# Expert rows stored already weighted, added to the residual inside the gather DMAs, and the last expert's tokens finished in its own slots

## Chip, cores and metric

The kernel runs on one core of one Trainium2 chip. The metric is the device time of one launch in microseconds (us). A core has TensorE (PE, matrix products), VectorE (DVE), ScalarE (ACT), GpSimd (POOL) and SyncE (SP). DMAs are issued from SP, ACT and POOL and move data between DRAM and the on-chip memory; those whose rows are picked by a list of indices are issued by POOL.

## The reference

One layer of a hybrid decoder on 1024 tokens of 1024 float32 values: a mixer (recurrent branch and attention) that is added to the residual, then a mixture of experts that is added too, then a last RMSNorm. Only the part behind the mixer matters here:

```
v = rms_norm(x, g_ffn)
# each token picks 1 of 4 groups and 2 of the 8 experts in it, with weights w0, w1
hb = silu(v[tok] @ w1[e]) * (v[tok] @ w3[e])        # 1024 -> 512
y  = hb @ w2[e]                                      # 512 -> 1024
out[tok] += y * w                                    # two experts per token
x = x + out
return rms_norm(x, g_final)
```

There are 32 experts with three matrices of 2 MB each, 2048 pairs of token and expert, some 64 per expert.

## The kernel before, in words

Three stages run one after the other: projections, mixer, and routing with experts. The change touches the last one, `route_experts`, which is `route` (in `rest`) followed by `experts`.

**Routing.** For each of the 8 tiles of 128 tokens PE ends the mixer's output projection, DVE adds it into `x2` (the residual, kept on chip as 8 tiles of 128x1024, in the profile's rows the tile `x`), ACT and DVE make the normed rows, and ACT stores them to `xn_d`. Small DVE steps choose the experts, PE counts ranks and builds `slots_i` (for each expert the tokens of its 96 slots), and DVE makes the weights `wgt`. POOL then gathers the rows of experts 0 and 1.

**Experts.** `BLK = 96` slots per expert, 32 experts, one after the other. Expert j has 6 pieces of weights of 1 MB (gate, up, down, two halves each), loaded by SP into 12 slots `e_raw`. Each piece is split into a high part `e_h` (ACT, L2031) and a low part `e_l` (DVE, L2037), so that PE can form three products per piece (L2053 for gate and up, L2066 for down). `hidden` (L2180) makes silu(gate) x up on DVE, `rows_out` (L2195) copies the result from `ps_y` to `e_y` on ACT, and `rows_store` (L2199) stores it to `y_d`, one row per slot, unweighted. The rows of expert j + 2 are gathered (L2121) while expert j is computed. A piece's load is issued when the slot that it overwrites is free (`load_piece`, L2021).

In the first six experts DVE also does small index work between its pieces: `surplus`, `places`, `destinations`, `blocks`, `row_order` (behind expert 4: each token's two rows of `y_d` in order of place, `EARLY` and `LATER`) and `shares` (behind expert 5: the weights that go with them). If an expert had more than 96 tokens, more blocks would follow in `beyond`. With these inputs there are none (the profile has 32 stores to `y_d`), so `beyond` is skipped.

**The end.** POOL waits for expert 30's store, then gathers the `EARLY` rows of all 8 token tiles into `cb_near` (L2272), and DVE adds each, times its share, into `x2` (L2455). POOL then waits for expert 31's store and gathers the `LATER` rows into `cb_far`. Per tile there follow: DVE adds (L2455), ACT squares with a row sum (L2392) and takes the root (L2394), DVE takes the reciprocal (L2467) and multiplies by it and by `g_final` (L2471), SP stores the tile (L2249).

Of the kernel before, what the change touches and what calls it, by code (L numbers as in the profile page):

```python
# [35 lines left out]
P = 128  # L36
D = 1024
# [71 lines left out]
class Kernel:  # L109
    def __init__(self, nc, ins, out):  # L110
# [13 lines left out]
        self.slots_d = dram("slots_d", (SLOTS + BLK, 1), I32)  # L124
# [1477 lines left out]
    def project_first(self):  # L1602
# [15 lines left out]
        self.e_idx = [high.put(f"e_idx{b}", [BLK, 1], I32) for b in range(2)]  # L1618
        tok = self.tok = high.put("rt_tok", [P, NT], I32)
        self.rows_of = high.put("rows_of", [P, 3, NT], I32)  # L1620
        self.share = high.put("share", [P, 3, NT])
# [23 lines left out]
        prod, before_t = put("rt_prod", [P, NT, NE]), put("rt_before_t", [P, NT + 1, NE])  # L1645
        e_base = self.e_base = put("rt_ebase", [P, NT, NE])
# [26 lines left out]
        def sync(sp):  # L1673
# [11 lines left out]
            sp.dma_start(k_.slots_d.rearrange("(p n) a -> p (n a)", p=BLK), zeros[:, :]).then_inc(filled, 16)  # L1685
            sp.wait_ge(filled, 16)
# [80 lines left out]
        def rest():  # L1767
# [7 lines left out]
            to_exp, exped = sem("rt_to_exp"), sem("rt_exped")  # L1775

            def sync(sp):
# [25 lines left out]
            def tensor(pe):  # L1803
# [60 lines left out]
                slots(3)  # L1864

# [25 lines left out]
            def vector(dve):  # L1891
# [120 lines left out]
    def load_piece(self, eng, piece, kind, half, e, first=False):  # L2012
        j, b, m = piece
        if not first:
# [7 lines left out]
            .then_inc(self.e_in[slot], 16)  # L2022

# [45 lines left out]
    def experts(self):  # L2069
# [16 lines left out]
        swapped, kept, here, one, two, row = (order.put(f"ls_{n}", [P, NT]) for n in ("swapped", "kept", "here", "one", "two", "row"))  # L2086
# [3 lines left out]
        total, mean, rstd, power = (final.put(f"cb_{n}", [P, NT]) for n in ("total", "mean", "rstd", "power"))  # L2090
        small = final.put("cb_small", [P, 1])
        over = {"near": Map(nc, self.work_start, self.high), "far": Map(nc, self.act_start + 4 * NT * D, self.raw_end)}
        near, far = ([over[n].put(f"cb_{n}{t}", [P, D]) for t in range(NT)] for n in ("near", "far"))
        EARLY, LATER, SURPLUS = range(3)
# [6 lines left out]
        g_in, const, surplus_ready, near_added, surplus_added, added, squared, rooted, powered, normed, out_stored = (  # L2101
            sem("cb_" + n) for n in ("g", "const", "surplus_ready", "near_added", "surplus", "added", "squared", "rooted", "powered", "normed", "stored"))
        ROOT = D ** -0.5

# [7 lines left out]
        def gather(pool, j, b, slots, t=None):  # L2112
            if type(j) is not int or j >= 2:
                pool.wait_ge(x_mm, j - 1)
            if t is not None:

                pool.wait_ge(gathered[1 - b], 16 * ((j + 1) // 2))
                pool.wait_ge(idx_in[b], 16 * (t // 2 + 1))
                load_slots(pool, j + 1, 1 - b)
                slots = idx[b][:, 0:1]  # L2120
# [3 lines left out]
        def load_slots(pool, j, b):  # L2124
            pool.dma_start(idx[b][:, :], k_.slots_d[bass.ds(BLK * j, BLK), :]).then_inc(idx_in[b], 16)
# [50 lines left out]
        def hidden(dve, j, up_piece):  # L2176
# [3 lines left out]
            dve.tensor_tensor(hid[:, :], silu[:, :], ps_u, ALU.mult).then_inc(hid_out, 1)  # L2180
# [43 lines left out]
        def sync(sp):  # L2224
# [8 lines left out]
            for m, kind, half, e in k_.loads_of(0):  # L2233
                k_.load_piece(sp, (0, 0, m), kind, half, e, True)
# [11 lines left out]
            beyond(sp, other, before=lambda: sp.wait_ge(near_added, NT))  # L2246
            for t in range(NT):
                sp.wait_ge(normed, t + 1)
                sp.dma_start(k_.out[t * P:(t + 1) * P, :], far[t][:, :]).then_inc(out_stored, 16)  # L2249
            sp.wait_ge(out_stored, 16 * NT)  # L2250

        def gpsimd(pool):

            for j in range(2, NE):
                gather(pool, j, j % 2, k_.slots_i[0:BLK, j:j + 1])
            pool.wait_ge(dest_out, 2)
# [339 lines left out]
```

## Time and profile before

| | us |
|---|---|
| median of 3 runs (1738.04 to 1739.92) | 1738.9 |
| time of the profiled execution | 1735.9 |
| its span | 1734.2 |
| last product of expert 31 ends | 1694.85 |
| last store of the output is issued | 1730.4 |

The span is the part of the execution in which instructions ran; every time below is counted from its start. PE is busy for 94% of it. The page's fourth part, the chain of work that ended last, says which work the end was waiting for; the windows say how fast the DMAs moved data meanwhile.

### The profile page before, as it was taken

What the parts mean: (1) busy time and instruction counts of PE and PEld (TensorE: products, weight loads), DVE (VectorE), ACT (ScalarE), POOL (GpSimd) and SP (SyncE); (2) the same over time, 40 slices, a digit from 0 to 9 for tenths busy, and PEclk for the clock granted to TensorE, in tenths of its full rate; (3) what the DMA queues carried; (4) which work ended last, traced back from release to release, by engine and by line L of the source; (5) the groups of instructions that cost most, each with busy time, mean ns of one, the idle gap of its engine ahead of it and who ended that gap; (6) DMA issues with size and microseconds to landing.
All of it is one profiled execution on the core that took longest, in us unless ns stands there. A gap on an engine that the chain in (4) does not pass through costs nothing. (4 is left out here: it accounts for less than half of the span.)

```text
span 1734.2 us, 22943 instructions
## 1 busy us (share of the span) xinstructions
PE 1638.7 (94%) x8288; PEld 1311.6 (76%) x8288; DVE 1240.2 (72%) x1505; ACT 897.0 (52%) x1038; POOL 130.0 (7%) x180
## 2 busy tenths in 40 slices
PE   6999999999999999999989999699999999999990
PEld 6888888888888898778878898566677777777760
DVE  6877776666349882277764426799988888888886
ACT  6333343334236751166641112377777878777773
POOL 1000000000011100022200000100000000000003
PEclk9999999999999999999999999799999999999995
DMA  5354453334244442577762411699999999999988
GB/s 172 86 178 151 158 174 106 103 106 131 98 150 145 137 132 102 205 247 241 241 204 97 148 63 61 217 387 398 397 391 396 392 398 391 398 393 395 397 317 298
DMA packets 187095, 398.97 MB, mean 230 GB/s; under 512 B 16576, under 2 KB 96592, under 8 KB 186000
## 3 DMA queue, kind: packets, MB, share of 16 engines
q1 hardware_dynamic: 172464, 336.96, 53.9%
q0 software_dynamic: 8384, 29.63, 5.6%
q10 hardware_dynamic: 6176, 31.46, 4.8%
q8 instruction: 42, 0.69, 0.2%
q14 instruction: 29, 0.24, 0.0%
HBM read 326.35 MB, written 71.65 MB: 229 GB/s over the span
## 5 line engine op out<-in xcount | busy, mean ns | idle before, releaser
L2037 DVE TENSOR_TENSOR e_l<-e_raw,e_h 128x2048 fp32r<-128x2048 f32 x192 | 439.1, 2290 | 64.2 <-ACT e_h L2031 63.4
L2031 ACT ACTIVATE e_h<-e_raw 128x2048 fp32r<-128x2048 f32 x192 | 367.9, 1917 | 86.0 <-PE ps L2066 46.8
L2053 PE MATMUL ps<-e_h,e_xth 128*96 128x512 f32 x512 | 205.2, 401 | 5.0 <-DVE e_l L2037 3.0
L2053 PE MATMUL ps<-e_h,e_xtl 128*96 128x512 f32 x512 | 202.7, 396 | 0.0
L2053 PE MATMUL ps<-e_l,e_xth 128*96 128x512 f32 x512 | 202.0, 394 | 0.0
L823 DVE TENSOR_TENSOR wn_stl<-wn_stl,ps 128x512 f32<-128x512 f32 x140 | 95.9, 685 | 55.3 <-PE ps L771 48.2
L223 PE MATMUL ps<-uh,w_h 128*128 128x512 f32 x384 | 122.0, 392 | 6.0 <-DVE ul L1340 3.0
L223 PE MATMUL ps<-uh,w_l 128*128 128x512 f32 x384 | 121.5, 391 | 0.0
L223 PE MATMUL ps<-ul,w_h 128*128 128x512 f32 x384 | 121.3, 391 | 0.0
L2053 PEld LDWEIGHTS ps<-e_h,e_xth 128*96 128x96 f32 x512 | 83.0, 162 | 45.1 <-issue 7.3
L2053 PEld LDWEIGHTS ps<-e_h,e_xtl 128*96 128x96 f32 x512 | 83.1, 162 | 36.2
L2053 PEld LDWEIGHTS ps<-e_l,e_xth 128*96 128x96 f32 x512 | 83.4, 163 | 32.1
L795 ACT ACTIVATE wn_stl<-wn_stl 128x512 f32<-128x512 f32 x48 | 30.4, 633 | 132.3 <-DVE wn_stl L823 132.3
L223 PEld LDWEIGHTS ps<-uh,w_h 128*128 128x128 f32 x384 | 72.4, 189 | 22.3 <-DVE ul L1340 3.8
L2066 PE MATMUL ps<-e_h,e_hth 128*96 128x512 f32 x256 | 81.9, 401 | 2.1 <-DVE e_htl L2190 2.1
L223 PEld LDWEIGHTS ps<-ul,w_h 128*128 128x128 f32 x384 | 72.4, 189 | 15.1
L223 PEld LDWEIGHTS ps<-uh,w_l 128*128 128x128 f32 x384 | 72.4, 189 | 15.2
L2066 PE MATMUL ps<-e_l,e_hth 128*96 128x512 f32 x256 | 79.8, 392 | 0.0
L2066 PE MATMUL ps<-e_h,e_htl 128*96 128x512 f32 x256 | 79.7, 392 | 0.0
L201 ACT ACTIVATE w_h<-w_raw 128x2048 fp32r<-128x2048 f32 x18 | 34.4, 1911 | 83.4 <-DMA w_raw<-w_lru_out 45.2
L2121 POOL DMA_INDIRECT e_xg<-xn_d,slots_i x30 | 42.0, 1400 | 469.5 <-PE ps L2132 469.5
L233 PE MATMUL ps<-w_h,uh 128*128 128x256 f32 x256 | 73.6, 287 | 2.1 <-issue 2.1
(695 smaller groups left out, 3648.2 us busy)
## 6 DMA issues: line engine op xcount, KB each, us to landing
e_raw<-w_exp_gate SPq DMA_DIRECT2D x64, 1024.0 KB, 20.9
e_raw<-w_exp_up SPq DMA_DIRECT2D x64, 1024.0 KB, 21.0
e_raw<-w_exp_down SPq DMA_DIRECT2D x64, 1024.0 KB, 21.1
wn_raw<-w_in SPq DMA_DIRECT2D x40, 512.0 KB, 4.8
at_qk<-qk_d ACTq DMA_DIRECT2D x6, 2048.0 KB, 9.1
y_d<-e_y ACTq DMA_DIRECT2D x32, 384.0 KB, 6.4
y_d<-zeros POOLq DMA_DIRECT2D x22, 384.0 KB, 4.5
w_raw<-w_in SPq DMA_DIRECT2D x8, 1024.0 KB, 5.4
```

The lines of the kernel that those rows point to most:

```text
L201: act.activation(self.w_h[s][:, :, :], self.w_raw[s][:, :, :], ACT.Copy).then_inc(self.w_hi[s], 1)
L223: mm = pe.matmul(ps[:, h * HALF:(h + 1) * HALF], w[:, k, :], u[:, k, h * HALF:(h + 1) * HALF], start=first, stop=last)
L233: mm = pe.matmul(ps, u[:, k, rows], w[s][:, k, :], start=first, stop=last)
L795: act.activation(result, result, ACT.Gelu_apprx_tanh if HALVED[n][0] == "G" else ACT.Sigmoid).then_inc(final, 1)
L823: dve.tensor_tensor(out, part, bank(n, name), ALU.add).then_inc(added, 1)
L2031: act.activation(self.e_h[m % SPLIT][:, :, :], self.e_raw[slot][:, :, :], ACT.Copy).then_inc(self.e_hi[m % SPLIT], 1)
L2037: dve.tensor_tensor(self.e_l[slot][:, :, :], self.e_raw[slot][:, :, :], self.e_h[m % SPLIT][:, :, :].bitcast(F32), ALU.subtract).then_inc( ...
L2053: mm = pe.matmul(ps, x[:, k, :], w[:, k, :], start=first and first_piece, stop=last and last_piece)
L2066: mm = pe.matmul(ps[:, c * HALF:(c + 1) * HALF], x[:, at, :], w[:, 2 * k + c, :], start=first, stop=last)
L2121: pool.indirect_dma_start(out=xg[b][:, :], out_offset=None, in_=k_.xn_d, in_offset=bass.IndirectOffsetOnAxis(ap=slots, axis=0)).then_inc(g ...
```

## The change

- **Weights early.** Sixteen small products at the end of routing put each slot's weight where the slot is (`slot_w`, in the memory of `rt_prod`), and `hidden` multiplies by it, so that `y_d` holds weighted rows.
- **Adds in the DMA.** `EARLY` and `LATER` rows are gathered straight into `x2` with an add in the DMA; `cb_near` stays as scratch for the squares, and DVE's 16 adds are gone. `EARLY` now covers experts 0 to 29 and starts when the first down piece of expert 31 has landed; `LATER` covers experts up to 30 and no longer waits for expert 31. A row that lies beyond is replaced by the last slot of the last covered expert, which is empty and so zero.
- **The last expert in its slots.** `x2` is also stored to `x2_d` during routing. In expert 16's and 17's time POOL gathers the residual of expert 31's 96 tokens into `cb_last_x` and looks up their other row; that row is added at the end by an adding gather, and DVE adds `ps_y` directly. These 96 rows are normed like a ninth tile and scattered to the output.
- **Output.** Tiles 0 to 5 are stored whole by SP; tiles 6 and 7 are scattered by POOL without the rows that belong to expert 31, and the 96 rows come last. The order of finishing is 0 to 5, the 96 rows, 6, 7.
- ACT takes expert 30's rows out of PSUM and stores them ahead of the split of expert 31's first down piece.

```diff
@@ rest (routing)
+                def keep(t):
+                    sp.wait_ge(rows_added, t + 1)
+                    sp.dma_start(k_.x2_d[t * P:(t + 1) * P, :], k_.x2[:, t, :]).then_inc(x2_stored, 16)
+                for t in range(NT - 1):
+                    keep(t)
                 sp.wait_ge(rows_mm, NT)
                 for m in range(4):
                     k_.load_piece(sp, (0, 0, m), ("gate", "up")[m // 2], m % 2, 0, True)
+                keep(NT - 1)
...
+                pe.wait_ge(spread, 2)
+                for s in range(2):
+                    for t in range(NT):
+                        mm = pe.matmul(ps_w, at_rank[s][:, t, :], at_expert[s][:, t, :],
+                                       start=(s, t) == (0, 0), stop=(s, t) == (1, NT - 1))
+                mm.then_inc(weigh_mm, 1)
...
+                for s in range(2):
+                    dve.tensor_tensor(at_expert[s][:, :, :], oh[s][:, :, :],
+                                      k_.wgt[:, s, :].unsqueeze(2).to_broadcast([P, NT, NE]), ALU.mult).then_inc(spread, 1)
@@ hidden
-            dve.tensor_tensor(hid[:, :], silu[:, :], ps_u, ALU.mult).then_inc(hid_out, 1)
+            weight = k_.slot_w[0:BLK, 0, bass.ds(j, 1)] if weight is None else weight
+            dve.scalar_tensor_tensor(out=hid[:, :], in0=silu[:, :], scalar=weight, in1=ps_u, op0=ALU.mult, op1=ALU.mult)\
+                .then_inc(hid_out, 1)
@@ gpsimd
+            def indexed(to, of, index, done, add=False):
+                pool.indirect_dma_start(out=to, out_offset=None, in_=of, in_offset=bass.IndirectOffsetOnAxis(ap=index, axis=0),
+                                        **({"compute_op": ALU.add} if add else {})).then_inc(done, 16)
+            def add_rows(which, t, done):
+                upto = {EARLY: LAST - BLK, LATER: LAST}.get(which, SLOTS)
+                indexed(k_.x2[:, t, :], k_.y_d[0:upto, :], k_.rows_of[:, which, t:t + 1], done, add=True)
...
+                if j == NE // 2:
+                    pool.wait_ge(ordered, 7)
+                    pool.dma_start(k_.front_d.rearrange("(p t) a -> p (t a)", p=P), k_.rows_of[:, FRONT, :]).then_inc(last_in, 16)
+                    pool.wait_ge(k_.x2_stored, 16 * NT)
+                    indexed(last_x[:, :], k_.x2_d, k_.slots_i[0:BLK, NE - 1:NE], last_in)
...
-            pool.wait_ge(ordered, 3)
-            pool.wait_ge(y_stored[0], 16 * (NE // 2))
+            k_.piece_in(pool, (NE - 1, 1, 4))
+            pool.wait_ge(y_stored[0], 16 * (NE // 2 - 1))
             pool.wait_ge(y_stored[1], 16 * (NE // 2 - 1))
             for t in range(NT):
-                rows(EARLY, t, near, near_in)
...
+                add_rows(EARLY, t, near_in[t])
+            pool.wait_ge(y_stored[0], 16 * (NE // 2))
+            pool.wait_ge(last_in, 48)
+            for t in range(NT):
+                pool.wait_ge(near_in[t], 16)
+                add_rows(LATER, t, far_in[t])
+                if t == 1:
+                    indexed(last_x[:, :], k_.y_d[0:LAST, :], last_front[:, 0:1], last_in, add=True)
+            for t in range(PLAIN, NT):
+                scatter(t, k_.rows_of[:, TO, t:t + 1])
+            pool.wait_ge(out_stored, 16 * PLAIN)
+            scatter(NT, last_to[:, 0:1])
@@ scalar, from the last expert on
+            rows_out(act, j - 1, 0, (j, b, 1))
+            rows_store(act, j - 1, 0)
             k_.piece_hi(act, (j, b, 4))
-            rows_out(act, j - 1, 0, (j, b, 1))
             act_silu(act, j, (j, b, -1))
-            rows_store(act, j - 1, 0)
             k_.piece_hi(act, (j, b, 5))
             h_high(act, j, (j, b, 1))
-            rows_out(act, j, 1, (j, b, 5))
-            rows_store(act, j, 1)
...
+            for at, e in enumerate(ENDING):
+                if e < NT:
+                    act.wait_ge(far_in[e], 16)
+                else:
+                    act.wait_ge(last_added, 1)
+                squares(e, at + 1)
@@ vector, the end
+            for at, e in enumerate(ENDING):
+                if ENDING[min(at + 1, NT)] == NT:
+                    k_.piece_done(dve, (NE - 1, 1, 5))
+                    dve.wait_ge(last_in, 64)
+                    dve.tensor_tensor(last_x[:, :], last_x[:, :], ps_y[:, :], ALU.add).then_inc(last_added, 1)
+                finish(e, at + 1)
```

`finish` is the reciprocal and the last multiplication of before (L2467, L2471); `squares` is L2392 and L2394. `shares` is replaced by `endings`, which makes the index lists for the scatters and the last expert.

On POOL at the end, the order before was 8 gathers into `cb_near` (the first two are shown), then behind the wait for expert 31's store 8 into `cb_far`:

```order
L2267 MEMSET cb_power_10034 128x8
L2268 MEMSET cb_small_10035 128x1
L2272 DMA cb_near0_10036<-y_d,rows_of_5357 128x1024
L2272 DMA cb_near1_10037<-y_d,rows_of_5357 128x1024
...
L2300 TENSOR_TENSOR cb_total_10031<-cb_power_10034 128x8
L2272 DMA cb_far0_10044<-y_d,rows_of_5357 128x1024
```

In the changed kernel the same place of POOL reads as follows; the destination of all 16 is the residual `x2` itself:

```order
L2339 MEMSET cb_small 128x1
L2306 DMA x_5346<-y_d,rows_of 128x1024 x10
L2306 DMA cb_last_x<-y_d,cb_last_front 96x1024
L2306 DMA x_5346<-y_d,rows_of 128x1024 x6
L2357 DMA out<-cb_far_10050,rows_of 1024x1024
L2357 DMA out<-cb_far_10051,rows_of 1024x1024
L2357 DMA out<-e_y_10015,cb_last_to 1024x1024
```

17 adding gathers now stand in one row, and three scatters of the output stand behind them on the same queue.

On DVE behind expert 5, `shares` stood before (`ls_` names are scratch of 128x8, `share` its result):

```order
L2399 TENSOR_TENSOR ls_one_10026<-ls_kept_10024,wgt_56 128x8
L2399 TENSOR_TENSOR ls_two_10027<-ls_swapped_10023,wgt_56 128x8
L2399 TENSOR_TENSOR share_5358<-ls_one_10026,ls_two_10027 128x8
...
L2399 TENSOR_TENSOR share_5358<-share_5358,ls_one_10026 128x8
L2452 COPY share_5358<-ls_one_10026 128x8
```

Its 9 operations are replaced by the 16 of `endings` at the same place:

```order
L2535 CAST ls_row_10024<-rows_of_5357 128x8
L2536 TENSOR_SCALAR ls_row_10024<-ls_row_10024 128x8
L2537 CAST ls_one_10023<-rt_tok_5356 128x8
L2487 TENSOR_TENSOR ls_row_10024<-ls_row_10024,ls_one_10023 128x8
L2539 CAST rows_of_5357<-ls_row_10024 128x8
...
L2547 TENSOR_TENSOR cb_last_at_10033<-cb_last_at_10033,cb_last_to_10032 96x1
L2549 COPY cb_tok_w_10031<-rt_tok_5356 128x8
...
L2551 CAST cb_last_to_10032<-ls_one_10023 96x1
```

At the end DVE now has, instead of adds between the last multiplications, only these pairs and one add for the last expert:

```order
L2556 RECIPROCAL cb_rstd_10028<-cb_rstd_10028 128x1
L2558 SCALAR_TENSOR_TENSOR cb_far4_10048<-x2_5346,cb_rstd_10028,cb_g_10026 128x1024
L2603 TENSOR_TENSOR cb_last_x_10035<-cb_last_x_10035,ps3 96x1024
L2556 RECIPROCAL cb_rstd_10028<-cb_rstd_10028 128x1
L2558 SCALAR_TENSOR_TENSOR cb_far5_10049<-x2_5346,cb_rstd_10028,cb_g_10026 128x1024
L2556 RECIPROCAL cb_rstd_10028<-cb_rstd_10028 96x1
L2558 SCALAR_TENSOR_TENSOR e_y0_10015<-cb_last_x_10035,cb_rstd_10028,cb_g_10026 96x1024
```

The 16 adds of L2455 are gone from this queue.

## Rows read from the trace of the kernel before

**Rows 1.** Windows of the expert stage: engines' busy us, granted clock, DMA share, GB/s.

```profile
core 0: us, PE busy (x) PEld busy (x) DVE busy (x) ACT busy (x) POOL busy (x), PEclk, DMA share, GB/s
1160.00:1678.00 518.00, 515.60 (x2445) 363.56 (x2444) 461.54 (x296) 406.21 (x292) 39.52 (x30) 1.00 1.03 396
1680.00:1686.00 6.00, 5.57 (x25) 3.56 (x23) 4.21 (x3) 5.21 (x4) 0.00 (x0) 1.00 0.25 78
```

**Rows 2.** The chain that ended last, at the end: start, us, what.

```profile
1689.08 5.77 PE ps L2066 x24
1694.87 1.03 ACT e_y L2195
1695.92 6.68 DMA y_d<-e_y
...
1706.37 5.10 DMA cb_far<-y_d,rows_of
...
1729.07 1.28 DVE cb_far L2471
```

**Rows 3.** POOL's timeline at the end: start, us, instruction, idle before.

```profile
1686.76 2.67 POOL L2272 DMA_INDIRECT cb_near<-y_d,rows_of  x1 [59.26 <-DMA y_d<-e_y]
1697.97 1.03 POOL L2272 DMA_INDIRECT cb_near<-y_d,rows_of  x1 [0.30 <-issue]
1715.23 0.94 POOL L2272 DMA_INDIRECT cb_far<-y_d,rows_of  x1 [0.30 <-issue]
```

**Rows 4.** All 16 gathers of L2272: us from issue to landing.

```profile
DMA to landing us min/median/max: 5.1/6.0/7.5
```

**Rows 5.** The 32 gathers of 96 rows into `e_xg`: us from issue to landing.

```profile
DMA to landing us min/median/max: 4.3/8.1/9.1
```

**Rows 6.** Windows of the end, columns as in Rows 1.

```profile
1686.00:1690.00 4.00, 1.47 (x8) 1.09 (x9) 3.02 (x3) 0.49 (x1) 2.94 (x2) 1.00 0.00 0
1690.00:1704.00 14.00, 4.83 (x22) 3.07 (x20) 7.71 (x7) 2.51 (x3) 8.23 (x8) 0.77 0.93 327
1676.00:1678.00 2.00, 2.00 (x11) 1.38 (x10) 1.84 (x2) 1.14 (x2) 0.00 (x0) 1.00 1.03 410
```

**Rows 7.** The last loads: SP's queue, then ACT's split of expert 31's down pieces.

```profile
1657.42 5.79 SPq L2021 DMA_DIRECT2D e_raw<-w_exp_down  x2
1680.11 1.92 ACT L2031 ACTIVATE e_h<-e_raw 128x2048 fp32r<-128x2048 f32 x1 [0.85 <-PE ps L2066]
```

**Rows 8.** Loads of `e_raw` issued from 1656 to 1660: us from issue to landing.

```profile
DMA to landing us min/median/max: 20.4/20.5/20.6
```

**Rows 9.** The finishing of the last tile, ACT and DVE.

```profile
1726.40 1.06 ACT L2392 ACTIVATE cb_near<-x 128x1024 f32<-128x1024 f32 x1 [0.98 <-DVE x L2455]
...
1727.58 0.29 ACT L2394 ACTIVATE cb_rstd<-cb_mean,cb_small 128x1 f32<-128x1 f32 x1
1728.88 0.15 DVE L2467 RECIPROCAL cb_rstd<-cb_rstd 128x1 f32<-128x1 f32 x1
1729.07 1.28 DVE L2471 SCALAR_TENSOR_TENSOR cb_far<-x,cb_rstd,cb_g 128x1024 f32<-128x1024 f32 x1
```

**Rows 10.** DVE's timeline behind expert 5, first and last of nine.

```profile
1239.34 0.16 DVE L2399 TENSOR_TENSOR ls_one<-ls_kept,wgt 128x8 f32<-128x8 f32 x1
...
1240.94 0.17 DVE L2452 COPY share<-ls_one 128x8 f32<-128x8 f32 x1
```

**Rows 11.** Waits of PE from 1233 to 1246: us in total, times, longest.

```profile
PE ps L2053 <- DVE e_l L2037: 0.5, 1, 0.5
```

**Rows 12.** Timeline of PE and DVE at the start of the experts.

```profile
1108.99 1.49 PE L1843 MATMUL ps<-rt_ate,rt_atr 128*96 128x32 f32 x8 [1.93 <-DVE rt_atr L1965]
1111.97 0.17 DVE L1894 TENSOR_TENSOR wgt<-wgt,rt_ex 128x8 f32<-128x8 f32 x1
1115.93 1.54 PE L2132 MATMUL ps<-ident,e_xg 96*128 96x96 f32 x8 [5.45 <-DMA e_xg<-xn_d,slots_i]
1167.24 0.42 DVE L2399 TENSOR_TENSOR rt_ebase<-rt_ebase,ls_past 128x256 f32<-128x256 f32 x1
```

More of the change, by code:

```diff
@@ L2085, in experts @@
         dst = [order.put(f"ls_dst{s}", [P, NT]) for s in range(2)]
-        swapped, kept, here, one, two, row = (order.put(f"ls_{n}", [P, NT]) for n in ("swapped", "kept", "here", "one", "two", "row"))
+        one, row = (order.put(f"ls_{n}", [P, NT]) for n in ("one", "row"))
         warm = order.put("e_warm", [1, 2])
@@ L2245, in sync @@
             sp.dma_start(g_b[:, :], k_.ins["g_final"].partition_broadcast(P)).then_inc(g_in, 16)
[L2246 to L2250, printed above, removed]
-        def gpsimd(pool):
+            for e in range(PLAIN):
+                sp.wait_ge(normed, ENDING.index(e) + 1)
+                sp.dma_start(k_.out[e * P:(e + 1) * P, :], far[e][:, :]).then_inc(out_stored, 16)
@@ new lines, in gpsimd, with again @@
+            for t in range(PLAIN, NT):
+                scatter(t, k_.rows_of[:, TO, t:t + 1])
+            pool.wait_ge(out_stored, 16 * PLAIN)
+            scatter(NT, last_to[:, 0:1])
+            def again(n):
+                all_stored(n)
+                pool.tensor_tensor(spare[:, :], small[:, :], small[:, :], ALU.mult).then_inc(const, 1)
+                pool.wait_ge(const, 2)
+                pool.wait_ge(reloaded, 16 * NT)
+                for which in (LOW, HIGH):
+                    for t in range(NT):
+                        if which == HIGH:
+                            pool.wait_ge(far_in[t], 32)
+                        add_rows(which, t, far_in[t])
@@ L2297, in gpsimd @@
+            beyond(pool, lambda j, b, t: gather(pool, j, b, None, t), after=again)
             pool.wait_ge(idx_in[0], 16 * (n // 2 + 1))
             pool.wait_ge(idx_in[1], 16 * ((n + 1) // 2))
-            pool.wait_ge(const, 2)
-            pool.tensor_tensor(total[:, :], power[:, :], power[:, :], ALU.mult).then_inc(const, 1)
-            pool.wait_ge(const, 3)
-            for t in range(NT):
-                rows(LATER, t, far, far_in)
         def tensor(pe):
@@ L2445, in shares @@
-            def shares():
-                for which, of_kept, of_swapped in ((LATER, 1, 0), (EARLY, 0, 1)):
-                    tt(one[:, :], kept[:, :], k_.wgt[:, of_kept, :], ALU.mult)
-                    tt(two[:, :], swapped[:, :], k_.wgt[:, of_swapped, :], ALU.mult)
-                    tt(k_.share[:, which, :], one[:, :], two[:, :], ALU.add)
-                tt(one[:, :], k_.share[:, EARLY, :], here[:, :], ALU.mult)
-                tt(k_.share[:, SURPLUS, :], k_.share[:, EARLY, :], one[:, :], ALU.subtract)
-                did(dve.tensor_copy(k_.share[:, EARLY, :], one[:, :]))
@@ L2454, in add @@
-            def add(rows, which, t, done):
-                dve.scalar_tensor_tensor(out=k_.x2[:, t, :], in0=rows[t][:, :], scalar=k_.share[:, which, t:t + 1],
-                                         in1=k_.x2[:, t, :], op0=ALU.mult, op1=ALU.add).then_inc(done, 1)
-            def surplus_rows(n):
-                dve.wait_ge(near_added, NT)
-                for t in range(NT):
-                    dve.wait_ge(near_in[t], 32)
-                    add(near, SURPLUS, t, surplus_added)
-                dve.wait_ge(surplus_added, NT)
@@ L2507, in vector @@
             h_low(dve, j)
-            for t in range(NT):
-                dve.wait_ge(near_in[t], 16)
-                add(near, EARLY, t, near_added)
+            dve.wait_ge(g_in, 16)
+            for at, e in enumerate(ENDING):
[4 more added lines that the diff above has]
+                finish(e, at + 1)
             def other(j, b, t):
```

192 lines of the change are left out of this document (120 added, 72 removed).

## The prediction

> **What bounds the kernel now.** I read the windows of the expert stage first, then the chain of waits at its end, then the timelines of POOL, ACT and DVE there. From 1160 to 1678 us PE is busy for 515.6 of 518 us and the DMAs are busy all the time at 396 GB/s [rows 1]. Both are full: PE sets the pace, and the weight stream just keeps up. The stream ends near 1680 and from 1680 to 1686 the DMAs move only 78 GB/s [rows 1], while expert 31 is still computed until 1694.85. What follows is the tail, and the chain shows it without PE: expert 31's rows are copied (1.03 us), stored (6.68 us), gathered as `LATER` rows (the gather on the chain lands at 1711.47), then eight tiles go through DVE, the last of them from 1729.07 [rows 2]. The tail from 1694.85 to the end at 1734.2 is 39.4 us, and this change is aimed at it. Its `EARLY` gathers begin at 1686.76 on POOL, and the `LATER` ones end their issue at 1716.17 [rows 3].
>
> **Where the tail starts in the changed kernel.** The store and the gather of expert 31's rows leave the path, since its tokens are finished from PSUM. The first `EARLY` gather waits for expert 31's first down piece. That load is issued at 1657.42 [rows 7], and loads of that time land 20.6 us later [rows 8], at 1678.0. Expert 29's store is over by then (`rows_store` of expert 29 goes out one expert earlier than expert 30's). The gather of the residual for 96 tokens puts 0.39 MB into the full weight stream, 1.0 us at 396 GB/s, so the start is **1679.0** instead of 1686.76. Eight gathers took POOL 12.2 us (1686.76 to 1699.0) [rows 3], so it comes to `LATER` at 1691.2. Expert 30's store, now ahead of a 1.92 us split on ACT [rows 7], is over before that, so this wait costs nothing. The split itself starts some 1.1 us later and still ends before DVE is through with the product that PE waits for: no cost.
>
> **The adding gather is the term that decides.** A gather of a tile moves 0.524 MB. No row of this trace shows a DMA that adds, so I bound it. From below it costs what a copy costs, 1.28 us at 410 GB/s [rows 6]. From above it costs twice that, 2.56 us, since it must read the old tile as well as the new rows. Less than a copy is excluded, because it moves no fewer bytes. The nearest row is the same gather of the same rows in this tail: from 1690 to 1704 the eight `EARLY` tiles and one store of 0.39 MB moved at 327 GB/s [rows 6], so a tile took 0.524 / 0.327 = **1.60 us**, with POOL's issue as the pace. An add whose second read fits into the gaps of that pace would leave it there. I take 1.60 and keep both ends.
>
> **The sum.** POOL issues at 1679.0. No byte moved in the 3.2 us behind the first gather's issue (1686.76 to about 1690) [rows 3, 6], so data starts at 1682.2. Then the DMA engines have these jobs before the last tile of `x2` is complete, one behind the other on the same engines: 16 tiles and one of 96 rows (0.75 of a tile), 16.75 x 1.60 = 26.8 us; expert 30's store, 1.0 us; the output of tiles 0 to 4, which are finished by then, 5 x 1.28 = 6.4 us. That gives 1716.4, and 1.0 us for the landing (a gather lands 5.1 to 6.0 us from issue [rows 4], of which 3.2 and 1.28 are counted) gives 1717.4. The last tile is then squared and rooted, 1.5 us from 1726.40 to 1727.87, and multiplied, 1.5 us [rows 9]. With 0.2 us for the hand-overs and 0.3 us before POOL's issue this is 3.5. Tile 7's scatter takes POOL 0.94 + 0.30 us [rows 3], and the scatter of the 96 rows behind it lands 4.3 us from its issue, the shortest of 96 rows [rows 5]: together 9.0 us. The end is **1726.4** against 1734.2, a gain of 7.8 us. DVE and ACT need 1.5 us per tile each and are not late at 1.60 plus the stores.
>
> **POOL as a pace of its own.** With a copy's issue time, 8 issues take 11.9 us, so the last `LATER` gather is issued at 1703.1, lands 6.0 us later [rows 4] and the end is 1718.1, below the DMA's sum. POOL decides only if one adding gather takes it over 2.1 us to issue (16 of them and 15.0 us behind), and makes the change slower only above 2.5 us. Rows show 0.94 to 2.67 us [rows 3].
>
> **What the rest costs.** (1) Behind expert 5, `endings` has 16 small steps where `shares` had 9 in 1.8 us, so 0.20 us each [rows 10]; that is 1.4 us more, and PE already waits 0.5 us there [rows 11], so it all falls on PE. `row_order` has one step more and loses the overlap of two others, 0.3 us. PE ends up 1.7 us later, at 1696.6. The cover for this is that PE's end is no longer on the path: the ninth tile, which needs it, is added on DVE when tile 5 is complete, over 10 us later, and the weight stream has some 8 MB queued (20.5 us of landing [rows 8] at 396 GB/s) and keeps its time. Without that cover it would cost 1.7 us. (2) The 16 products of the weights wait for two DVE steps of 0.42 us that begin at 1112.14, so 1113.1, and take 2 x 1.49 = 3.0 us, to 1116.1; the first turn of `e_xg` started at 1115.93 [rows 12]: 0.2 us on PE, under the same cover. (3) `hidden` with a third operand is one DVE instruction as before, hidden behind PE's gate products: 0. (4) The stores to `x2_d` are 8 x 0.52 MB in a stage whose DMAs have room; the last stands behind the four first weight loads in SP's queue and ends 1.3 us after them, before the next load is issued: 0. (5) POOL's three extra gathers around experts 16 and 17 stand behind row gathers with an expert's time to spare: 0.
>
> **A rule against this change.** The rows above show copies only. The Trainium skill, in "Collectives: The Full Stack", section "The bandwidth ceiling: the fold count and why AG ≠ RS ≠ AR", says that a DMA that adds emits two read descriptors per chunk where a copy emits one, and measured a ratio of 1.93. By that rule a tile would cost an estimated 2.47 us, and the end would be an estimated 6.8 us later than before. No run here shows it yet.
>
> **Rivals.**
> - **The add takes the DMA engines twice.** In this kernel a tile would be read once from `y_d` and once from `x2` through the same 16 engines. At 2.56 us the 16.75 tiles take 42.9 us, the last tile is complete at 1733.5 and the end is 1742.5: 8.3 us **slower**, 1747.2 as a median. The point from which this decides is (1734.2 - 9.0 - 1.0 - 6.4 - 1.0 - 1682.2) / 16.75 = 2.07 us per tile. For it: before, POOL's pace and the DMA's (327 against 410 GB/s) leave only 0.32 us per tile unused, so a full second read has no gap to hide in. Against it: the second read is from on-chip memory and not from DRAM, and 410 GB/s may be a limit of the way into the chip and not of the reading side. Chance 0.24.
> - **The add is between.** At 1.86 to 2.28 us per tile the change is within 3.5 us of before, about 1739. Chance 0.16.
> - **The add is free.** At 1.28 us per tile the end is 1721.0, 13.2 us faster, 1725.7. For it: engines that stream 4 KB rows may fetch both operands side by side. Chance 0.20.
> - **It doesn't do what it says.** With more than 96 tokens for an expert the tail would be done again from `x2_d`. The 32 stores to `y_d` in the profile exclude this with these inputs. Chance 0.
>
> **How the numbers follow.** The profiled execution took 1735.9 us with a span of 1734.2, and the median is 1738.9, 3.0 us above it; I carry the difference over: 1738.9 - 7.8 = **1731.1 us**. The forecast (1.28 to 1.86 us, centred on 1.60) has 0.40. The range must take in both ends of the unknown price, 1725.7 and 1747.2, with little left over, since the three cases below the doubled price and half of the doubled one are inside: 1723.5 to 1747. A measurement of this kernel can tell about 0.2%, 3.5 us, from no change. Faster by more than that: 0.40 + 0.20 = 0.60; the same: 0.16; slower: 0.24. For the forecast alone the range is 1726 to 1735.
>
> **What the profile after would show.** The first adding gather is issued near 1679, 8 us earlier than before; if not, the piece's landing was misread. The windows from 1684 to 1716 tell the price: with 1.60 us per tile the DMAs' GB/s is near 330 while they are busy, with the doubled price it falls to near 200 at a busy share of 1. ACT's eighth square starts near 1717. PE's last product ends near 1696.6, and nothing waits for it. The last three DMAs are POOL's scatters, and the end is 9 us behind the landing of tile 7. The prediction is wrong if the price is above 1.86 us, if a row is scattered more slowly to DRAM than it is gathered, or if the adding gathers take POOL over 2.1 us each to issue.

## The result, and the profile after

| | before | after |
|---|---|---|
| median of the runs taken side by side | 1738.5 us (1736.3 to 1739.9) | 1754.8 us (1754.1 to 1756.2) |
| profiled execution | 1735.9 us, span 1734.2 | 1756.2 us, span 1754.5 |

The ratio is 1.009, with a 95% interval from 1.0077 to 1.0102: **16 us slower**, where 7.8 us faster was forecast.

The windows of the end come first. The columns are the stretch, then the busy us of PE, PEld, DVE, ACT and POOL (with instructions), the granted clock of PE, the DMA share and GB/s.

```profile
core 0: us, PE busy (x) PEld busy (x) DVE busy (x) ACT busy (x) POOL busy (x), PEclk, DMA share, GB/s
1696.00:1712.00 16.00, 7.35 (x24) 4.72 (x24) 0.53 (x2) 0.50 (x2) 13.56 (x9) 0.75 1.06 211
1722.00:1734.00 12.00, 0.00 (x0) 0.00 (x0) 4.73 (x7) 4.33 (x9) 0.00 (x0) 0.50 1.05 273
1736.00:1742.00 6.00, 0.00 (x0) 0.00 (x0) 4.20 (x6) 2.71 (x6) 0.00 (x0) 0.50 0.55 199
1751.00:1754.50 3.50, 0.00 (x0) 0.00 (x0) 0.00 (x0) 0.00 (x0) 0.00 (x0) 0.50 0.00 0
1160.00:1678.00 518.00, 513.82 (x2439) 362.29 (x2438) 463.61 (x304) 404.97 (x290) 43.59 (x32) 1.00 1.03 396
```

The last row answers to [rows 1]: the expert stage runs as before. The first row is the finding. Only adding gathers are under way there, the DMA engines are busy all the time (1.06), and they deliver 211 GB/s, where copies came at 410 [rows 6]. A tile of 0.524 MB takes 0.524 / 0.211 = **2.48 us**, 1.94 times the 1.28 us of a copy. In the second row each added tile goes with one output tile, which is why the rate is higher.

The chain of waits shows what this does to the end (start, us, what; it answers to [rows 2]).

```profile
1664.00 19.59 DMA e_raw<-w_exp_down
...
1683.86 1.63 POOL x L2306
...
1716.21 25.86 DMA x<-y_d,rows_of
1742.09 1.16 ACT cb_near L2461 x2
...
1745.92 0.72 POOL out L2357
...
1747.22 0.94 POOL out L2357
```

The chain no longer goes through PE, the copy and the store of expert 31: that part of the change works. The first adding gather is issued at 1683.86, as soon as the down piece has landed (1683.60). But the last, issued at 1716.21, lands 25.9 us later. The queue of the DMA engines is that long. The group of the gathers and ACT's last squares say the same:

```profile
L2306 POOL DMA_INDIRECT x<-y_d,rows_of x16: 1537/1544/2557, 1683.9 to 1716.2; - x16
...
who waited for it (us, times):
  ACT cb_near L2461: 33.9, 8
  POOL out L2357: 27.1, 2
...
DMA to landing us min/median/max: 6.3/12.5/25.9
```

```profile
1738.28 1.06 ACT L2461 ACTIVATE cb_near<-x 128x1024 f32<-128x1024 f32 x1 [0.98 <-DMA x<-y_d,rows_of]
...
1742.09 1.06 ACT L2461 ACTIVATE cb_near<-x 128x1024 f32<-128x1024 f32 x1 [2.34 <-DMA x<-y_d,rows_of]
```

The squares start 3.81 us apart, one added tile and one output tile (2.48 + 1.31), and ACT idles for the DMA 33.9 us in all. Before, a gather landed 5.1 to 7.5 us after its issue [rows 4]. On POOL an adding gather takes 1.54 us to issue instead of 0.94 [rows 3], at a pitch of 1.85 us (2.02 us on average from 1683.86 to 1716.21, as the first six take 1.54 to 2.56), below the 2.48 us of the DMA engines.

The start has changed too. These are rows of PE and DVE at the beginning of the experts, which answer to [rows 12].

```profile
1112.45 1.49 PE L1857 MATMUL ps<-rt_ate,rt_atr 128*96 128x32 f32 x8 [1.93 <-DVE rt_atr L1985]
1116.45 5.33 PE L1882 MATMUL ps<-rt_ate,rt_atr 128*96 128x32 f32 x32 [2.51 <-DVE rt_ate L2014]
1121.59 1.52 PE L2168 MATMUL ps<-ident,e_xg 96*128 96x96 f32 x8
```

From the first of these rows to the first turn of `e_xg` it is 9.14 us; before it was 6.94 (1108.99 to 1115.93). So 2.2 us are lost here, since the 16 products take 5.33 us. The rest of the 5.7 us by which this turn is later is there before the routing stage, in code that the change does not touch: a product of the mixer that started at 903.41 now starts at 906.87, and PE's first product of the last token tile at 1033.08 instead of 1029.62. In c1 below, with the same code up to there, it starts at 1029.15. So these 3.5 us are a difference between executions. Before's profiled one lies 2.6 us under its median and after's 1.4 us above its own.

### The profile page after: what moved, and what is told of

It reads as the page before. It is cut to its first block and busy times, and to the rows that moved or that the text cites. A ratio compares the mean times of both kernels' runs of the same rounds, so it can differ in the third digit from the quotient of the medians.

```text
span 1754.5 us, 23040 instructions
## 1 busy us (share of the span) xinstructions
PE 1647.6 (94%) x8320; PEld 1319.0 (75%) x8320; DVE 1228.0 (70%) x1502; ACT 896.9 (51%) x1040; POOL 145.6 (8%) x185
```

## Experiments

The theory is that **an adding gather costs the DMA engines 2.48 us, and the tail waits for them**. The rivals are that the loss lies in the later start (the weights), or in the scatters and the longer end. All ratios below are to the kernel before on the same chip, in the same session.

### One part at a time

**e1: all gathers copy.**

```diff
-indexed(k_.x2[:, t, :], ..., done, add=True)
+indexed(k_.x2[:, t, :], ..., done, add=False)      # and the gather into last_x
```

> The changed kernel with every adding gather at the end turned into a plain copying gather of the same rows into the same place (the sums are left out, so the output holds one expert's row where residual plus two rows belong). Theory A, an added tile costs the DMA engines 2.48 us where a copied one costs 1.28: 16.75 tiles x 1.20 = 20 us less DMA work, of which a few stay because the rows of expert 30 land only at about 1698: 1733 to 1738 us against 1754.8, windows of the gathers at about 400 GB/s instead of 210, and the issue on POOL back at 0.94 us. Rival B, the loss is in the later start of the gathers (5.6 us) and the longer end behind the last landing (3.4 us): those stay here, so no less than 1750 us.

Measured: 1736.8 us, ratio 0.9977 (0.9967 to 0.9986). Against 1.009 that is 0.0113, or 19.7 us less. Its windows:

```profile
1690.00:1704.00 14.00, 9.20 (x34) 5.71 (x32) 4.83 (x4) 3.44 (x4) 11.42 (x9) 0.88 0.85 294
1712.00:1722.00 10.00, 0.00 (x0) 0.00 (x0) 8.26 (x12) 7.92 (x18) 0.00 (x0) 0.50 1.03 418
```

The DMA engines are back at 418 GB/s and POOL's issue at 0.94 us. The theory's 20.1 us of engine time stand against 19.7 measured. Start and end stayed as they are, so the rival falls. The page's third part has the queue of POOL's DMAs (packets, MB, share of the 16 engines' span), first in the changed kernel, then in e1:

```profile
q0 software_dynamic: 9072, 31.70, 7.1%
q0 software_dynamic: 9072, 31.70, 6.0%
```

Packets and bytes are the same. Their time is 7.1% of 1754.5 = 124.6 us against 6.0% of 1735.1 = 104.1 us, so the adds cost 20.5 us of the engines. A second read is counted in neither row: the runs show the price of an add, and not what the engines do in it. That e1 beats the kernel before is no gain to be had: it leaves the sums out.

**e2: only the early pass adds.** The flag becomes `add=which == EARLY`.

> The changed kernel with adding gathers in the early pass only (8 tiles), copies in the later pass and for expert 31's other rows (those sums are left out). Theory A, a price per added tile: the 8.75 copies save 8.75 x 1.20 = 10.5 us, 1744 us, and the landings of the later pass with an output between them come 2.6 us apart instead of 3.82. The step from here to the kernel with copies only is under 8 x 1.20 = 9.6 us, since part of the early pass lies beside the wait for expert 30's rows. Rival B, start and end: over 1752 us.

Measured: 1742.8 us, ratio 1.0022 (1.0009 to 1.0034), 11.8 us less than the full change where 10.5 were expected; the step from e1 is 7.8 us for 8 tiles, under 9.6. Both rates stand in one trace:

```profile
1690.00:1708.00 18.00, 10.81 (x41) 6.84 (x39) 5.62 (x4) 5.04 (x6) 14.65 (x12) 0.88 1.04 209
1716.00:1728.00 12.00, 0.00 (x0) 0.00 (x0) 10.22 (x15) 9.14 (x20) 0.00 (x0) 0.50 1.03 416
```

So the cost is a price per added tile, on the DMA engines, and goes with the number of tiles.

**e3: the kernel before, with the weights alone** (`spread`, 16 products, the copy to `slot_w`, `hidden` with a weight).

> The kernel before with the routing part of the change alone: slot weights by 16 products, their copy out of PSUM, and the hidden rows multiplied by them (the ending of before is kept and multiplies by the shares again, so the weight is in the output twice). Theory A: the 5.3 us of products in front of the first turn cost 2.2 us, and 16 hidden multiplications longer by 0.06 us cost nothing: 1740 to 1741.5 us against 1738.5. Rival: the whole 5.6 us of later start come from here: 1744 us. My prediction on record had 0.2 us.

Measured: 1742.2 us, ratio 1.0022 (1.0011 to 1.0032), so 1.9 to 5.6 us slower. In its trace the products take the same 5.33 us:

```profile
1112.99 1.49 PE L1847 MATMUL ps<-rt_ate,rt_atr 128*96 128x32 f32 x8 [1.93 <-DVE rt_atr L1975]
1116.98 5.33 PE L1872 MATMUL ps<-rt_ate,rt_atr 128*96 128x32 f32 x32 [2.50 <-DVE rt_ate L2004]
1122.12 1.52 PE L2146 MATMUL ps<-ident,e_xg 96*128 96x96 f32 x8
```

The median lies a little above the expected 1740 to 1741.5. The 2.2 us that the trace shows are inside the interval; the interval is too wide to say whether there is more. This kernel's end still waits for PE and for expert 31's store, so its time says nothing of the changed kernel, where they left the path. For that its trace has another number: counted from PE's first product of the last token tile, the first down piece of expert 31 lands 1.0 us later than before (1682.81 - 1033.42 against 1677.99 - 1029.62).

**e4: no scatter**, eight plain stores (`PLAIN = 8`), expert 31's rows computed and not stored.

> The changed kernel with all eight tiles stored by plain stores of SP and no scatter at all (the last expert's own rows are computed and not stored, so that its tokens are wrong in the output). Theory A, the scatters' share of the end: behind the last multiply, which ended at 1745.1, there were 9.4 us to the end of the span; with a plain store 3.9 us as in the kernel before: 5.5 us less, 1749 us, the gathers unchanged at 210 GB/s. Rival, the end is set by the last landing alone: 1754 us. Rival, the scatters are the loss: 1738 us.

Measured: 1750.0 us, ratio 1.0063 (1.0046 to 1.008), 4.7 us less than the full change. That is near the expected 1749; with both intervals taken together the difference is 1 to 8 us. The gathers are as they were, and the end looks different:

```profile
1696.00:1712.00 16.00, 7.14 (x24) 4.50 (x23) 0.00 (x0) 0.00 (x0) 13.26 (x10) 0.72 1.06 211
1744.00:1747.00 3.00, 0.00 (x0) 0.00 (x0) 0.00 (x0) 0.00 (x0) 0.00 (x0) 0.50 0.43 175
```

Bytes move until shortly before the end of the span at 1747.2. Behind scatters the span goes on for 3.5 us in which nothing moves (the row 1751.00:1754.50 above; in e1 too it is 0 GB/s from 1732 to 1735.1). Over all traces the last output lands 1.2 us before the end of the span where that end is a plain store (the kernel before, e3 and e4), and 3.4 to 3.7 us before it where it is a scatter (in the 14 traces that have this landing). The scatters are a real part of the loss, about a quarter of what the adds cost.

**c3: the products split**, 9 in front of the first turn of `e_xg` and 7 behind it.

```diff
+weigh(pairs[:9])            # in the routing stage
 turn_x(pe, 0, 0)
+weigh(pairs[9:])            # where PE waited for x low
 gate(pe, 0, 0, 0, (0, 0, 0))
```

> The changed kernel with 9 of the 16 weight products in front of the first turn of expert 0 and 7 behind it, where PE waits for DVE's x low part. Theory A (the products stand on the path of the start): the first turn comes 2.3 us earlier, of which 0.4 us are lost behind it: 1752.5 to 1753.5 us against 1754.8. Rival (the start is set by the loads and gathers): 1754.8 us.

Measured: 1753.4 us, ratio 1.0084 (1.0066 to 1.0102).

```profile
1114.14 3.09 PE L1881 MATMUL ps<-rt_ate,rt_atr 128*96 128x32 f32 x18 [2.51 <-DVE rt_ate L2017]
1117.05 1.52 PE L2171 MATMUL ps<-ident,e_xg 96*128 96x96 f32 x8
1118.36 2.34 PE L1881 MATMUL ps<-rt_ate,rt_atr 128*96 128x32 f32 x14
```

The distance from the slots' products to the first turn is 6.91 us again (1110.14 to 1117.05), so at this point the 2.2 us are recovered. The times lie where expected, but cannot tell 1 us from none. The trace shows why little of it arrives. Counted again from PE's first product of the last token tile (1030.68 in c3), the turn of expert 4 comes 2.7 us earlier than in the changed kernel (1179.77 against 1184.90), the turn of expert 31 only 1.0 us earlier (1663.45 against 1666.82). Between them lies the index work behind expert 5, `endings`. There PE waits for DVE 1.86 us in both, where it was 0.50 [rows 11]. The row is the changed kernel's:

```profile
1251.59 0.45 PE L2080 MATMUL ps<-e_h,e_xth 128*96 128x512 f32 x1 [1.86 <-DVE e_l L2064]
```

Behind this wait the granted clock stays at 1.00 in the changed kernel's trace (first row), and falls in c3's (second row), in part of these 4 us to 0.50 (1.2 GHz):

```profile
1252.00:1256.00 4.00, 4.00 (x22) 2.78 (x21) 4.00 (x3) 1.05 (x2) 0.00 (x0) 1.00 1.02 413
1248.00:1252.00 4.00, 4.00 (x15) 2.74 (x14) 3.46 (x4) 0.60 (x2) 0.00 (x0) 0.61 1.03 414
```

The same fall stands in the traces of all ten kernels with split products and of c1, c2 and e1. It does not in those of d1, e2, e4 and f1, and not in the kernel before and e3, which have no `endings`. What sets it off was not taken apart.

### The adds back on VectorE

If the price is the DMA's, the rest of the change should gain once the adds are elsewhere. **c1** gathers copies into `near` and `far` and adds on DVE. **c2** leaves tiles 1, 3, 5 and 7 of the later pass to the DMA. **c4** is c2 with the split products.

```diff
-add_rows(EARLY, t, near_in[t])
+indexed(near[t][:, :], k_.y_d[0:LAST - BLK, :], ..., near_in[t])
...
+dve.tensor_tensor(k_.x2[:, t, :], k_.x2[:, t, :], near[t][:, :], ALU.add)
```

> The changed kernel with its adds moved back to DVE: early copies into near, later copies into far, expert 31's other rows into e_y, and a DVE addition of each; all the rest of the change is kept (weighted rows, last expert in its slots, scatters). Theory A: the gathers run at 410 GB/s and end near 1719 as in the kernel with copies only, and DVE becomes the limit behind them: eight early additions x 1.25 until about 1706, then 8 x (1.25 + 1.43) + 2.4 + 1.43 = 25.3 us to 1732, and 11.8 us of scatters and end: 1744 us. Rival (the adds do not matter, the start and end do): 1754 us. Rival (DVE keeps up): 1738 us.

> As the kernel with all adds on DVE, but tiles 1, 3, 5 and 7 of the later pass added by the DMA: the DMA engines have 4 x 2.48 + 4.75 x 1.28 + 6.4 = 22.4 us from about 1702, DVE 8 early additions, then 9 x 1.43 + 4 x 1.25 + 2.4 = 20.3 us from 1706; both end near 1727, and 11.8 us follow: 1739 to 1740 us. If the price of an add lay on POOL and not on the DMA engines, 1744 us or more.

> The kernel with half of the later adds on DVE and the products split as well: the two gains add, 1737 to 1738 us, level with the kernel before (1738.5) within 0.2 per cent.

Measured: c1 1749.4 us (1.0059), c2 1748.7 (1.0057), c4 1745.1 (1.0032, from 1.0020 to 1.0045). All beat the change, c1 by 0.0031 or 5.4 us, and all miss their expectation by 5 to 9 us. The timelines of c1 say why, POOL first and DVE behind it:

```profile
1692.28 8.69 POOL L2308 DMA_INDIRECT cb_near<-y_d,rows_of  x1 [0.30 <-issue]
```

```profile
1694.41 5.75 DVE L2609 TENSOR_TENSOR x<-x,cb_near 128x1024 f32<-128x1024 f32 x5
```

```profile
1696.00:1700.00 4.00, 4.00 (x19) 2.74 (x17) 4.00 (x4) 0.00 (x0) 4.00 (x1) 1.00 0.02 4
```

One issue takes 8.69 us and is over 0.8 us after the fifth addition, and the DMA engines run dry at 4 GB/s. It begins beside DVE's last split, and DVE goes from there into the additions without a pause. This was a new wait that the theory did not have.

**Is it the form of the instruction?** The kernel before adds with a scalar-tensor-tensor, and beside its additions no issue took over 1.8 us. **d1** takes that form with the constant 1.0, **f1** with a factor read from SBUF (`scalar=unit[:, :]`), as before does. **d2** is c4 with d1's form.

> All adds on DVE as before, but with the scalar-tensor-tensor operation (factor 1.0) that the kernel before used, in place of tensor-tensor. Seen in the run with tensor-tensor: an issue of a gather on POOL took 8.69 us beside five such additions in a row, and the DMA engines moved 4 GB/s from 1696 to 1700. Theory (a tensor-tensor on SBUF operands holds up POOL's issue, a scalar-tensor-tensor does not): that gap goes, no issue over 3 us, 1744 to 1746 us against 1749.4. Rival (any DVE work holds it up, or the gap is a wait for rows): 1749 us and again an issue of 8 us.

> All adds on DVE with scalar-tensor-tensor whose factor is read from a column of ones in SBUF, as the kernel before reads its shares, in place of the constant 1.0. Theory (the form with a constant holds up POOL's issue, the one with a column does not, as the issues of 0.95 to 1.38 us beside such additions in the trace of before say): no issue over 3 us, no gap in the DMA, additions of 1.28 us instead of 1.23, 5 us less than 1751.4: 1746 us. Rival (a train of any DVE work with both operands in SBUF holds up the issue): again 7.6 us for one issue and 1751 us.

> Tiles 1, 3, 5, 7 of the later pass added by the DMA, the other additions on DVE with scalar-tensor-tensor, weight products split 9 and 7. Against the same kernel with tensor-tensor (1745.1): the hold-up of POOL's issue goes, 4 to 5 us less, 1740 to 1741 us. Rival: no change, 1745 us.

Measured: d1 1751.4 us (1.0053), f1 1748.3 (1.0047), d2 1747.7 (1.0034). f1's rows:

```profile
1692.03 9.00 POOL L2309 DMA_INDIRECT cb_near<-y_d,rows_of  x1 [0.30 <-issue]
```

```profile
1694.16 6.05 DVE L2612 SCALAR_TENSOR_TENSOR x<-cb_near,cb_unit,x 128x1024 f32<-128x1024 f32 x5
```

My theory of the form fell twice: the issue is held up whatever the form.

**Is it the length of the train?** All kernels from here on have the split products of c4. **d3** has tiles 4 to 7 of the later pass added by the DMA and the rest by DVE; **d4** is d3 with every tile scattered when it is finished (`PLAIN = 0`); **f2** is d4 with f1's form. In **g1** tiles 1, 3, 5 and 7 of the early pass are added by the DMA too, so that DVE's additions come singly. In **g3** these are tiles 3 to 7, which leaves one train of three.

```diff
+        EARLY_BY_DMA = (1, 3, 5, 7)
...
+if t in EARLY_BY_DMA:
+    add_rows(EARLY, t, near_in[t])
```

> As the kernel with tiles 4 to 7 of the later pass added by the DMA (1742.8 us), but with tiles 1, 3, 5, 7 of the early pass added by the DMA too, so that VectorE's early additions come one at a time, 3.8 us apart. Theory (a long train of additions holds up POOL's issue): no issue over 3 us, no gap of the DMA engines, and with a gap of 4 to 6 us gone against 4 x 1.2 us of dearer gathers, most of which lie beside the wait for expert 30's rows: 1736 to 1739 us. Rival (the hold-up is something else than the train): an issue of 7 us again and 1743 us or more.

> Tiles 3 to 7 of the early pass added by the DMA, tiles 0 to 2 by VectorE in one train behind its last splits. Theory: a train of 3 additions behind two splits still holds up an issue, for 5 to 6 us instead of 8: 1739 to 1742 us. Rival (the place of the train does not matter if it is short): as the first, 1736 to 1739 us.

Measured: g1 1742.5 us (1.0025, from 1.0014 to 1.0035), g3 1746.4 us (1.0040), over the 1739 to 1742 expected of it. The longest issue of g1 and of g3, with DVE's work beside it:

```profile
1691.40 3.63 POOL L2318 DMA_INDIRECT cb_near<-y_d,rows_of  x1 [0.30 <-issue]
```

```profile
1692.92 1.27 DVE L2623 SCALAR_TENSOR_TENSOR x<-cb_near,cb_unit,x 128x1024 f32<-128x1024 f32 x1
```

```profile
1694.32 6.56 POOL L2318 DMA_INDIRECT x<-y_d,rows_of  x1 [0.31 <-issue]
```

```profile
1695.79 3.66 DVE L2623 SCALAR_TENSOR_TENSOR x<-cb_near,cb_unit,x 128x1024 f32<-128x1024 f32 x3
```

The issue ends 0.81, 0.81, 0.82 and 0.84 us behind the end of DVE's train in c1, d1, f1 and g1 (in g1 the train ends at 1694.19 and the issue at 1695.03), and 1.43 us behind it in g3, where it is an adding gather. These rows fit an issue that is done when DVE pauses; no run varied the pause alone. A pause can be short. In f1's train the five additions start 1.20 us apart (6.05 us is 4 x 1.20 and one of 1.27), since each finds its rows there (those of the fifth landed at 1696.03, and its addition starts at 1698.94), and no issue gets in. Later in f1 two additions start 1.24 us apart, each some 0.04 us behind the landing of its rows:

```profile
1708.18 1.38 POOL L2309 DMA_INDIRECT cb_far<-y_d,rows_of  x1 [0.30 <-issue]
```

```profile
1707.47 2.52 DVE L2612 SCALAR_TENSOR_TENSOR x<-cb_near,cb_unit,x 128x1024 f32<-128x1024 f32 x2 [1.63 <-DMA cb_near<-y_d,rows_of]
```

This issue is over at 1709.56, 0.85 us behind the start of the second addition (1708.71), and does not wait for its end. The additions of the kernel before stand 1.24 to 1.34 us apart in the same way. In these rows it is thus decided by whether DVE works off a queue or follows the landings, not by the number of additions alone, as my expectation had it. How long a pause must be was not measured.

The Trainium skill, in "SBUF — State Buffer", section "SBUF: two separate sides", says that GpSimd and VectorE share one pair of ports, held for a whole instruction by a VectorE operation in a 2-port mode, or by one with two SBUF inputs against a GpSimd operation that reads SBUF, and that GpSimd cannot write a DMA's descriptors while VectorE runs an operation in a 2-port mode. This case's traces agree that an issue on POOL can be shut out by VectorE. They differ on which operations do it: here it is additions with two SBUF inputs, and a whole train of them and not one instruction (9.00 us in f1). No run here shows that the ports are the cause.

With the train broken the DMA engines no longer run dry (178 and 227 GB/s in g1 in the two stretches from 1696 to 1704, 4 GB/s in c1 from 1696 to 1700). Yet g1 is level with f2, where 4 to 7 us less were expected. The four adds that break the train cost the DMA engines 4 x 1.20 = 4.8 us, which fits; no run took them apart.

### Is there a version that beats both?

> The same with tiles 4 to 7 added by the DMA instead of the odd ones: DVE has its additions at once while the copies land every 1.3 to 2.6 us, and the DMA has its dearer ones while DVE works off its queue. DMA and DVE overlap better: 1738 to 1740 us. Rival: the order does not matter, as with the odd tiles.

> The kernel with tiles 4 to 7 added by the DMA, and every tile's rows scattered as soon as they are finished, so that nothing waits for the plain stores and one scatter instead of two stands behind the last multiply: 1.3 us less than with two. Rival: the end is set by the last landing and a fixed time behind it, or the scatters hold back the gathers on POOL: no gain, or slower.

> Tiles 4 to 7 of the later pass added by the DMA, the other additions on DVE with the column of ones, products split, all tiles scattered when finished. By the theory the hold-up goes and the end comes 5 us or more before 1744.8: 1736 to 1740 us, under or level with the kernel before at 1739 to 1741. Rival: 1745 us.

> The same with all additions on DVE and none in the DMA. DVE has 8 x (1.28 + 1.43) + 2.4 + 1.43 = 25.5 us behind the early additions instead of 20.3: 4 to 5 us slower than with half of the adds in the DMA, 1741 to 1744 us. Rival (an add in the DMA is worth nothing even beside a busy DVE): equal to it or faster.

> The same with tile 4 of the later pass back on VectorE: 1.2 us less for the DMA engines, 1.3 us more for VectorE. Near the balance of both: within 1.5 us of the first.

| | adds in the DMA, later pass | us | ratio, interval |
|---|---|---|---|
| d3 | 4 to 7 | 1745.9 | 1.0026, 1.0013 to 1.0039 |
| d4, all scattered | 4 to 7 | 1744.8 | 1.0016, 1.0003 to 1.0028 |
| f2, all scattered | 4 to 7 | 1742.8 | 1.0025, 1.0013 to 1.0036 |
| f3, all scattered | none | 1747.8 | 1.0051, 1.0037 to 1.0065 |
| g2, as g1 | 5 to 7 | 1743.8 | 1.0033, 1.0020 to 1.0046 |

d3 came out at 1745.9 where 1738 to 1740 was expected, since the hold-up is in it too. d4 against d3 and g2 against g1 are within their intervals. f3 against f2 is not: four later adds in the DMA are worth 0.0026, 4.5 us, as expected. There DVE is the bound (in f3 it is busy for 16.66 of the 18 us from 1712 to 1730, at a DMA share of 0.68), and the DMA's dearer adds lie beside it. f2 and f3 both missed their expected times, by 3 to 4 us at the least, and both counted on an issue that is not held up (the longest takes 7.80 us in f2 and 7.81 in f3). No version beats the kernel before. The best are 0.2 to 0.3% over it, 3 to 5 us. Two things that all of them keep are of that size together: the first down piece lands some 2 us later than before (in g1 1680.82, counted from 1030.49), and the span ends 3.7 us behind the last output's landing instead of 1.2 (in g1 1736.5 and 1740.2). That they make up the difference was not tested.

## Why the prediction was wrong

In the profiled executions the end was forecast at 1726.4 and came at 1754.5. The 28.1 us divide so:

- **The price of an adding gather**, the step "I take 1.60 and keep both ends". It is 2.48 us: 16.75 x 0.88 = **14.7 us**. This term alone turns the sign, and e1 and e2 show it. The rival "the add takes the DMA engines twice" had the price, its 2.56 being 3% high. Its reason, a second read, stands in no row (e1's queue has the same packets and bytes). The rule quoted from the Trainium skill, "Collectives: The Full Stack", gave an estimated 2.47 us; the trace agrees with 2.48. The argument for 1.60 was that a second read could fit into the gaps of POOL's pace. The same paragraph on the rival had the numbers against it: those gaps are 0.32 us per tile, and another 1.28 us do not fit. The choice of the nearest row set aside what the same text had counted.
- **The start.** 1683.9 instead of 1679.0, 4.9 us. Of this 3.5 us are the difference between two executions, which the medians do not have. Without it the first down piece lands 2.1 us later than before where 1.0 was forecast, and POOL issues 0.3 us behind the landing. The step that failed here is the cover, that the weight stream "keeps its time". PE reaches expert 31's turn 3.9 us later (1666.82 - 1033.08 against 1659.39 - 1029.62). Part of this are the 16 products, 2.2 us where 0.2 was forecast: the row with x8 stands for four products, as each has two records, so 16 products are four such rows and not two. The other part is the index work of the first experts, where PE waits 1.9 us more (4.2 us against 2.3 from 1160 to 1650), near the 1.7 forecast. The load of that piece is issued 3.1 us later and lands 2.1 us later, so the cover held only in part. With the products alone (e3) it lands 1.0 us later. How much of the rest is the residual's gather no run shows.
- **The DMA's other work.** From the first issue to the last landing it was 58.2 us against 38.4; behind the price 5.1 us remain. In the row 1736.00:1742.00 the engines are busy for 0.55 of 6 us, so 2.7 us are an emptying queue where I had counted 1.0 for a landing. The other 3.4 us I cannot place in full. Some of it lies in slower stretches: a DMA share of 0.88 from 1694 to 1696, and 193 GB/s instead of 211 from 1712 to 1718 at a share of 1.06. The forecast of 6.4 us for five outputs fits the pitch of 3.81.
- **Behind the last landing** it took 12.4 us instead of 9.0. The finishing of the tile and the scatters fit, with the last one landing 3.8 us from its issue. The prediction put nothing behind this last landing. Before, the last output landed at 1733.01, 1.2 us ahead of the span's end, and behind scatters it is 3.5 us; e4 ties the difference to the scatters.

These make 14.7 + 4.9 + 5.1 + 3.4 = 28.1. Less the 4.4 us by which the two profiled executions lie apart from their medians (3.0 that I added, and 1.4), that is the 23.7 us between 1731.1 and 1754.8.

The range reached to 1747 because it gave the doubled price its full size and let every other term stay at its forecast. With the true price and those terms it comes to 1745.8. The misses in start, emptying queue and end all had one sign.

What held: expert 31's rows left the path. The first adding gather is bound to the landing of the down piece. POOL's issue did not set the pace: 1.85 to 2.02 us a gather against 2.48 on the DMA engines. (The limit of 2.1 in the prediction should read 2.0, by its own sum: (1726.4 - 15.0 - 1679.0) / 16.) The ninth tile never waited for PE, though PE ended near 1703.9 and not at 1696.6: it started later, and the granted clock was 0.50 (1.2 GHz) for a while, behind a stretch in which PE had done little (columns as above):

```profile
1694.00:1696.00 2.00, 0.47 (x4) 0.28 (x4) 2.00 (x2) 1.48 (x2) 1.70 (x2) 1.00 0.88 158
...
1698.00:1700.00 2.00, 2.00 (x6) 1.26 (x5) 0.00 (x0) 0.00 (x0) 1.70 (x2) 0.50 1.07 211
```

The 32 stores to `y_d` showed rightly that nothing was done again.

## What to carry to other kernels

Where a DMA takes over an addition, price it as nearly two copies until a trace says otherwise: here 2.48 us against 1.28. It paid only beside an engine that was later than the DMA, as with four tiles of f2 against f3, and not in a tail that waited for transfers. Work added early can reach the end through the loads that wait for it: here 3.9 us on PE moved the last loads' landing by 2.1. When a tail is rebuilt, look at the rows of its new last instruction too: an end behind scatters was not an end behind stores. And if the DMAs of POOL feed a tail, keep VectorE from working off a queue of additions beside their issue.

## What was not expected

- An adding gather delivers 209 to 211 GB/s at a DMA share of 1.04 to 1.06 where the copy delivers 410 to 418, and takes 1.54 us to issue instead of 0.94.
- The adding gathers had the same packets and bytes in the profile as the copies, and took 20.5 us more of the DMA engines' time.
- A train of VectorE operations on SBUF, 1.20 us apart, held one issue on POOL for up to 9.0 us, until 0.8 us behind the train's end, and left the DMA engines at 4 GB/s for 4 us.
- Behind the landing of a last scatter the span went on for 3.4 to 3.7 us, behind that of a last plain store for 1.2 us.
